# Moving the head norms, the residual scaling and one gate chunk in the second block of a two-block transformer kernel

## The edit

HELD becomes 22, so the chunks of slots 22, 23 and 24, all of gates, are held, and the scan stands one chunk earlier; the last transposed operand ("k") is turned in slot 21 beside "b". The last group norm steps move one slot back. The queries' and keys' head norms are computed ahead of the slot's `low` (and ScalarE's root ahead of its `high`), and all of the scaling is VectorE's, in four pieces. GpSimd no longer scales the residual; VectorE does, two tiles in each of the four `w_out` slots.

```diff
-HELD = 23
+HELD = 22
...
-NATURAL_SLOT = {"v": 19, "a": 20, "b": 21, "k": 22}
+NATURAL_SLOT = {"v": 19, "a": 20, "b": 21, "k": 21}
...
# second_tensor
-            if s != HELD and s != HELD + 1:
+            if not HELD <= s <= HELD + 2:
                 evac_wait(pe, m, s)
...
         if s == 7:
             pe.wait_ge(m["spread_read"], 9)
-            pe.wait_ge(m["qk_scaled"], 2)
             for j in range(6):
+                if j in (0, 3):
+                    pe.wait_ge(m["qk_scaled"], 2 if j == 0 else 4)
...
# second_scalar
+        if s == 7:
+            act.wait_ge(m["mean_ready"], 9 + 1)
+            A(t.qk_stats[:, 1, :], t.qk_stats[:, 0, :], ACT.Sqrt).then_inc(m["root_ready"], 1)
         if s not in (HELD - 2, HELD - 1):
...
-        if s == HELD + 1:
+        if s == ATT_OUT2:
             act.wait_ge(m["out_done"], 1)
             A(t.rwkv[0][:], t.out2[:], ACT.Copy).then_inc(m["rwkv_high"], 1)
...
# second_vector
+    def qk_norms():
+        dve.wait_ge(m["chunk_squared"], 6)
+        S = lambda i: t.qk_stats[:, i, :] if i < 2 else t.head_stats[:, :, :].rearrange("p a b -> p (a b)")
+        do(V.tensor_scalar(S(0), S(0), 1.0 / HEAD, EPS, ALU.mult, ALU.add), m["mean_ready"])
+        dve.wait_ge(m["root_ready"], 9 + 1)
+        do(V.reciprocal(S(1), S(1)))
+        do(tt(S(2), S(1), S(1), ALU.mult))
+        do(tt(S(2), S(2), S(0), ALU.mult))
+        do(V.tensor_scalar(S(2), S(2), -0.5, 1.5, ALU.mult, ALU.add))
+        do(tt(S(1), S(1), S(2), ALU.mult))
+        for at in (0, 12):
+            for h in range(TT):
+                qk = t.qk[:, h, at * HEAD:(at + 12) * HEAD].rearrange("p (h e) -> p h e", e=HEAD)
+                tt(qk, qk, S(1)[:, h * 24 + at:h * 24 + at + 12].unsqueeze(2).to_broadcast([P, 12, HEAD]), ALU.mult).then_inc(m["qk_scaled"], 1)
...
+        if s == 7:
+            qk_norms()
         if s not in (HELD - 2, HELD - 1):
             low(q + 2)
...
-        if s == 7:
...
-            qk = t.qk[:, 0, :].rearrange("p (h e) -> p h e", e=HEAD)
-            tt(qk, qk, S(1)[:, 0:24].unsqueeze(2).to_broadcast([P, 24, HEAD]), ALU.mult).then_inc(m["qk_scaled"], 1)
...
-        if s == HELD + 1:
+        if s == HELD + 2:
             dve.wait_ge(m["stats_turned"], 1 + 1)
             do(tt(flat(t.out2[:]), psf[:, 3072:4096], flat(t.out2[:]), ALU.mult))
...
             do(last)
+        if s == ATT_OUT2:
             do(tt(t.out2[:], t.out2[:], t.bonus[:], ALU.add))
             do(tt(t.out2[:], t.out2[:], t.gate2[:], ALU.mult), m["out_done"])
...
+        if OUT2 <= s:
+            for k in (2 * (s - OUT2), 2 * (s - OUT2) + 1):
+                V.scalar_tensor_tensor(c.xT[:, k, :], c.xT[:, k, :], c.par2[:, PAR2["final"]][:, k:k + 1], t.r_mem[:], ALU.mult, ALU.mult).then_inc(m["x_gained"], 1)
...
# second_pool
-    pool.wait_ge(m["qk_inverse"], 1)
-    qk = t.qk[:, 1, :].rearrange("p (h e) -> p h e", e=HEAD)
-    G.tensor_tensor(qk, qk, t.qk_stats[:, 1, 24:48].unsqueeze(2).to_broadcast([P, 24, HEAD]), ALU.mult).then_inc(m["qk_scaled"], 1)
...
-            G.tensor_tensor(c.xT[:], c.xT[:], c.par2[:, PAR2["final"]].unsqueeze(2).to_broadcast([P, KT, SEQ]), ALU.mult).then_inc(m["x_gained"], 1)
-            pool.wait_ge(m["x_gained"], 1)
-            G.tensor_tensor(c.xT[:], c.xT[:], t.r_mem[:].unsqueeze(1).to_broadcast([P, KT, SEQ]), ALU.mult).then_inc(m["x_gained"], 1)
```

More of the change, by code:

```diff
@@ L1323, in second_scalar @@
             natural_taken(s - 1)
-        if s == 7:
-            act.wait_ge(m["mean_ready"], 9 + 1)
-            A(t.qk_stats[:, 1, :], t.qk_stats[:, 0, :], ACT.Sqrt).then_inc(m["root_ready"], 1)
         if s == 8:
@@ L1544, in second_vector @@
             else:
-                if e == HELD - 1:
+                if e == GATES2 + 5:
                     dve.wait_ge(m["loras_ready"], 2)
@@ L1669, in second_vector @@
             dve.wait_ge(m["chunk_used"], TOTAL)
-        dve.wait_ge(m["x_gained"], 2)
+        dve.wait_ge(m["x_gained"], 8)
         at = slice(2 * b, 2 * b + 2)
@@ L1686, in second_pool @@
         G.tensor_tensor(S, S, t.stats[:, u % 2, 2, 0:H].unsqueeze(2).to_broadcast([P, H, 768 // H]), ALU.mult).then_inc(m["probs_ready"], 1)
-        if u == 5:
-            pool.wait_ge(m["spread_read"], 9)
-            pool.wait_ge(m["natural_read"], 1)
-            G.tensor_tensor(c.xT[:], c.xT[:], c.par2[:, PAR2["final"]].unsqueeze(2).to_broadcast([P, KT, SEQ]), ALU.mult).then_inc(m["x_gained"], 1)
-            pool.wait_ge(m["x_gained"], 1)
-            G.tensor_tensor(c.xT[:], c.xT[:], t.r_mem[:].unsqueeze(1).to_broadcast([P, KT, SEQ]), ALU.mult).then_inc(m["x_gained"], 1)
 SLOTS = 64
@@ L2265 @@
               "lru_gates_read", "decay_done", "room_done", "room_root", "scanned", "lru_out", "lru_high", "lru_split", "merged", "merged_high", "merged_split",
-              "rate_done", "x_turned", "prepared", "second_here", "natural_read", "turned_read", "chunk_squared", "qk_scaled", "qk_inverse", "qk_turned",
+              "rate_done", "x_turned", "prepared", "second_here", "natural_read", "turned_read", "chunk_squared", "qk_scaled", "qk_turned",
               "q_taken", "k_taken", "gate2_done", "x_gained", "part_mixed", "mixed", "squashed", "loras_ready", "sigmoids", "gates_copied", "kk_sums",
```

## What the kernel has to compute

```python
h = rms_norm(x, norm1_gain)
p = h @ w_in
q, k, v, p_rwkv, p_gate = jnp.split(p, ...)
q = rms_norm(heads(q), q_norm_gain[:, None, :])   # 12 heads of 64, each normed by itself
k = rms_norm(heads(k), k_norm_gain[:, None, :])
...                                               # three dilated window attentions, merged
y_att = att.reshape(B, S, ATT_OUT_WIDTH) @ w_att_out
y_rwkv = rwkv7_time_mix(p_rwkv, ...)              # a scan over time, group norm, gate, output product
gates = jax.nn.sigmoid(p_gate)
mixed = gates[..., :D] * y_att + gates[..., D:] * y_rwkv
x = x + mixed @ w_out
x = x + hierarchical_moe(rms_norm(x, norm2_gain), ...)
```

## Where the time went without the edit

| | before |
| --- | --- |
| time, median of 3 | 2243.66 us (2243.16 to 2245.6) |
| the profiled execution's own time | 2243.74 us |
| span of the profiled execution | 2242.0 us |
| busy: TensorE / weight loads / VectorE / ScalarE / GpSimd | 95% / 82% / 51% / 35% / 13% |
| chain that ended last, by engine | PE 85%, DVE 7%, ACT 3%, POOL 2% |
| GpSimd scales the second half of the queries and keys (L1681) | 4.27 us, from 1413.55 us |
| VectorE scales the first half (L1580) | 1.76 us, from 1413.44 us |
| one `low` on VectorE (L690), that of 1409.23 us / of 1415.12 us | 2.29 / 4.85 us |
| GpSimd scales the residual (L1690, L1692) | 3.79 and 4.62 us, from 1487.59 us to 1496.1 us |
| one gate chunk on TensorE (L330, 48 matmuls, at 1674.79 us) | 5.85 us |

### One profiled run, no edit

How to read it: one execution, slowest core, us unless ns; L and a number is a source line. 1 busy time by engine, 2 the same in 40 slices (tenths; PEclk the granted TensorE clock), 3 DMA queues, 4 the chain that set the end, 5 groups by cost and what they waited for, 6 DMA issues and landing times.

```text
span 2242.0 us, 35903 instructions
## 1 busy us (share of the span) xinstructions
PE 2134.8 (95%) x15908; PEld 1839.0 (82%) x15908; DVE 1147.6 (51%) x1281; ACT 793.9 (35%) x926; POOL 283.8 (13%) x131
## 2 busy tenths in 40 slices
PE   6999999999999999999999999989988799999997
PEld 6999989999999999989999999888988444444442
DVE  6565556766556565555875556676765211111111
ACT  4443455644334443456544345444023100000000
POOL 4213020011112213020011111130000000000000
PEclk9999999999999999999999999999989799999999
DMA  6454433545445554433545455331016699999993
GB/s 234 171 196 174 165 114 131 184 155 206 178 184 188 186 198 169 151 132 132 183 155 196 184 187 202 135 113 57 1 59 285 261 426 425 425 424 425 425 426 157
DMA packets 61692, 470.75 MB, mean 210 GB/s; under 512 B 11232, under 2 KB 12256, under 8 KB 13280
## 3 DMA queue, kind: packets, MB, share of 16 engines
q1 hardware_dynamic: 61536, 468.43, 53.8%
HBM read 467.36 MB, written 1.05 MB: 209 GB/s over the span
## 4 chain that ended last, share of the span: by engine, by line
PE 85%; DVE 7%; ACT 3%; POOL 2%; issue 1%; DMA 0%; SPq 0%; DVEq 0%; ACTq 0%; POOLq 0%
PE psum L330 39%; PE psum L342 12%; PE psum L1837 10%; PE psum L1875 5%; PE psum L1110 3%; PE psum L1822 3%; PE psum L1855 2%; PE psum L1018 2%; PE psum L1156 2%; DVE weights_low L690 2%; ACT weights_high L542 1%; POOL probabilities L2253 1%; DVE inputs_a_low L694 1%; DVE inputs_b_low L694 1%; DVE mixed L1592 1%
## 5 line engine op out<-in xcount | busy, mean ns | idle before, releaser
L690 DVE TENSOR_TENSOR weights_low<-weights_raw,weights_high 128x2048 fp32r<-128x2048 f32 x246 | 575.1, 2341 | 328.4 <-ACT weights_high L542 327.8
L542 ACT ACTIVATE weights_high<-weights_raw 128x2048 fp32r<-128x2048 f32 x246 | 470.3, 1914 | 741.7 <-PE psum L330 462.0
L330 PE MATMUL psum<-inputs_a_high,weights_high 128*128 128x256 f32 x1744 | 502.2, 288 | 22.2 <-DVE weights_low L690 20.4
L330 PE MATMUL psum<-inputs_a_low,weights_high 128*128 128x256 f32 x1744 | 494.9, 284 | 0.0
L330 PE MATMUL psum<-inputs_a_high,weights_low 128*128 128x256 f32 x1744 | 494.5, 284 | 0.0
L330 PEld LDWEIGHTS psum<-inputs_a_high,weights_high 128*128 128x128 f32 x1744 | 336.0, 193 | 29.3 <-DVE weights_low L690 21.3
L330 PEld LDWEIGHTS psum<-inputs_a_low,weights_high 128*128 128x128 f32 x1744 | 336.2, 193 | 0.5
L330 PEld LDWEIGHTS psum<-inputs_a_high,weights_low 128*128 128x128 f32 x1744 | 335.9, 193 | 0.0
L330 PE MATMUL psum<-inputs_b_high,weights_high 128*128 128x256 f32 x896 | 257.0, 287 | 2.5 <-DVE inputs_b_low L694 2.2
L330 PE MATMUL psum<-inputs_b_low,weights_high 128*128 128x256 f32 x896 | 255.2, 285 | 0.0
L330 PE MATMUL psum<-inputs_b_high,weights_low 128*128 128x256 f32 x896 | 255.2, 285 | 0.0
(11 more groups left out here) (482 smaller groups left out, 2962.8 us busy)
## 6 DMA issues: line engine op xcount, KB each, us to landing
weights_raw<-in_stream_dram SPq DMA_DIRECT2D x245, 1024.0 KB, 4.8
gate_up<-in_experts_dram SPq DMA_DIRECT2D x64, 2048.0 KB, 19.2
down<-in_experts_dram SPq DMA_DIRECT2D x64, 1024.0 KB, 17.9
rel_bias<-in_bias_dram SPq DMA_DIRECT2D x1, 2304.0 KB, 8.3
memory_turned<-in_memT_dram SPq DMA_DIRECT2D x2, 1024.0 KB, 7.8
residual_turned<-in_xT_dram SPq DMA_DIRECT2D x1, 1024.0 KB, 6.8
out_dram<-residual SPq DMA_DIRECT2D x4, 256.0 KB, 2.0
gate_a_blocks<-in_wa_dram SPq DMA_DIRECT2D x4, 128.0 KB, 5.2
```

Of the source, the lines that this page charges most:

```text
L330: last = nc.tensor.matmul(ps[:, bank, f * SEQ:(f + 1) * SEQ], x, y, start=(k == 0 and n == 0 and f == 0), stop=(k == kt - 1 and n == 2), s ...
L542: nc.scalar.activation(t.high[:, q % NBUF, :], t.raw[:, q % NBUF, :], ACT.Copy).then_inc(m["high_done"], 1)
L690: V.tensor_tensor(t.low[:, q % NBUF, :], t.raw[:, q % NBUF, :], t.high[:, q % NBUF, :].bitcast(F32), ALU.subtract).then_inc(m["split_done" ...
```

## Timing with the edit

Change in run time: -0.69%.

| | before | after |
| --- | --- | --- |
| time, median of 4 | 2243.41 us (2241.76 to 2245.6) | 2229.22 us (2226.53 to 2231.8) |
| ratio to before | | 0.9931, 95% interval 0.9919 to 0.9944 |
| the profiled execution's own time | 2243.74 us | 2231.8 us |
| span of the profiled execution | 2242.0 us | 2229.7 us |
| busy: TensorE / weight loads / VectorE / ScalarE / GpSimd | 95% / 82% / 51% / 35% / 13% | 96% / 82% / 51% / 36% / 12% |

The kernel is 14.2 us faster by the medians. The profiled execution of after is the longest of its four, so its span shows 12.3 us.

What follows compares the result with a forecast made beforehand. TensorE was taken to bound the second block nearly everywhere, so the change is worth what it takes from TensorE's waits. The terms 3 + 9 + 5.5 = 17.5 us gave 2226 us, range 2219 to 2235 us.

Steps and rivals of the forecast that it cites:

- Residual, gain 9: VectorE's mixing steps freed of GpSimd's residual scaling: TensorE waits of 5.5 and 1.6 us and low clock go, gain 9 us.
- the clock term: Behind the 5.5 us wait TensorE runs at granted clock 0.55, 21 matmuls where 31 fit: about 2 us more.
- Norms, gain 3, with a new wait of nearly 2 us: Head norms: the 5.0 us wait for GpSimd's scaling goes, nearly 2 us of waiting comes at the last transposes, gain 3.
- Held chunk, gain 5.5, with a new wait of 2 to 3 us at the RWKV output product: 8.6 us hole ahead of the attention output takes 5.85 us of work; new wait 2 to 3 us, gain 5.5.
- The experts shift with the rest.: Experts behind the second block should move with the rest, as their loads start when the buffers come free.
- The way to the other side: Scan inputs not ready a chunk earlier, norms delaying the next chunks' splits: TensorE waits longer, 2252 us; slower given 0.03.

## Review

### Why the prediction was right, and which terms were mis-sized

The prediction was 2226 us: 2243.7 us less three gains, 3 at the head norms, 9 at the residual and 5.5 for the held chunk, 17.5 in all. The kernel went from 2243.41 to 2229.22 us, 14.2 us, inside the range of 2219 to 2235. The three mechanisms are the right ones; the first two terms were too large, by about 1 and 1.6 us, and of the third 1 us was lost to a lower clock in this trace.

The measured gain has two main causes of nearly the same size. The first is that VectorE and GpSimd no longer work on SBUF at the same time just ahead of an instruction of TensorE that waits for VectorE. With the residual's scaling moved from GpSimd to VectorE alone the kernel took 2238.33 us in place of 2244.44, and the stretch in which GpSimd had scaled went from 95.08 to 87.65 us. With two GpSimd instructions of the same output shape put back into the kernel after, which multiply by ones, it took 2235.87 us, and the stretch, 87.64 us without them, took 94.11. The second is the third gate chunk, which moved 5.7 us of TensorE's work from before the scan into a hole of 8.6 us behind it: alone it brought the kernel from 2244.44 to 2236.78 us. By the traces the first gave 7.4 us and the second 4.3 (with the other parts) to 5.3 (alone), which is the 5.7 us less what was given back behind the scan; by the times of the two kernels the second gave more (7.7 against 6.1 us), but their intervals, 5.2 to 10.8 and 3.8 to 9.4 us, overlap too far to rank them.

Step by step:

- "Residual, gain 9": without GpSimd beside them, six steps of VectorE that mix the RWKV inputs (`mixed`, 128x256) were to take far less than 11.33 us, and three things were to go with that, a wait of TensorE of 5.5 us, one of 1.6 us for the low-rank inputs that ScalarE squashes, and about 2 us of low clock. The gain was 7.4 us. The steps fell to 3.67 us, and the 5.5 us wait went, as did the low clock behind it (0.55 before in 1500 to 1504 us, 1.00 after in 1488 to 1494 us). The row that the clock term was read from, 21 matmuls in 4 us where 31 fit, gives only 1.3 us; but with the residual moved alone 7.4 us were won, 5.5 of them the wait, and the later wait grew by 0.2, which leaves 2.1 us: the term was right for the whole stretch of low clock. The mis-sized term is the 1.6 us wait for the squashed inputs, which was put down to VectorE's lateness and stayed, at 1.8 us. The chain that ended last in the kernel after shows why (start, us, what; pieces of it):

```profile
1480.43 5.75 PE psum L330 x48
...
1486.26 1.91 ACT weights_high L542
...
1489.25 2.20 DVE weights_low L690
1491.45 2.38 DVE mixed L1598 x6
...
1494.51 2.29 DVE weights_low L690
1496.81 1.20 DVE mixed L1598 x3
...
1499.76 0.64 ACT mixed L1357
```

  From TensorE's last matmul of slot 15 (a slot is the work on one weight chunk) at 1486.2 us this path needs 14.2 us, to 1500.4, for two weight splits, nine mixing steps, parts of the attention, a table load and the squashing; TensorE's own work of slots 16 and 17 with the attention's transposes between them needs 12.5 (TensorE is there at 1498.7 us). GpSimd does nothing in this time, so the wait is what this chain is longer than TensorE's work. One wait that ended late because of another was counted as if both had one cause.

- "Norms, gain 3, with a new wait of nearly 2 us": the head norms ahead of the weight split and all on VectorE were to end a wait of 5.0 us for GpSimd and to bring one for the reading of the turned queries. The gain was 2.1 us. The new wait is there and measures 3.3 us; this is the mis-sized term. It ends with a step of VectorE (1418.28 us), and the 20 transposes ahead of it take 2.34 us at full clock, where the 24 of before took 4.60 us, so TensorE comes early and waits longer. The low clock, which the prediction left out of this term, moved: before it lay on the transposes, after on the chunk behind them (stretches: us, busy us and instructions of PE, PEld, DVE, ACT, POOL, granted clock, DMA share, GB/s; first the kernel before, then the kernel after):

```profile
1418.00:1423.00 5.00, 5.00 (x30) 5.00 (x30) 4.32 (x7) 1.35 (x4) 0.00 (x0) 0.64 0.35 131
```

```profile
1412.90:1418.20 5.30, 2.09 (x20) 1.85 (x17) 5.30 (x6) 4.12 (x7) 0.00 (x0) 0.97 0.33 104
1418.20:1421.20 3.00, 2.88 (x14) 2.88 (x15) 1.63 (x5) 0.84 (x2) 0.00 (x0) 0.50 1.01 418
1421.20:1427.60 6.40, 6.40 (x53) 6.15 (x52) 0.00 (x0) 1.44 (x1) 0.00 (x0) 0.99 0.12 50
```

  Behind the wait TensorE runs 3 us at 0.50, its lower level of 1.2 GHz. The 24 transposes now take 3.45 us in two parts, 1.15 less, and the next chunk takes 6.62 us in place of 5.74, 0.9 more; with 1.7 us less of waiting that makes 2.0 of the 2.1 us. The Trainium skill, in TensorE: Matmul & The Clock Gate, What's actually happening, says that the clock gate has two states, 1.2 and 2.4 GHz, and that idleness sets the lower one; the 0.50 behind a wait of 3.3 us agrees.

- "Held chunk, gain 5.5, with a new wait of 2 to 3 us at the RWKV output product": a third gate chunk was to stand behind the scan in place of before it. Before the scan 5.7 us were won, the hole of 8.6 us shrank to 1.1, and the new wait measures 2.4 us. Behind the scan 1.4 us were given back in this trace. With the chunk held alone it was 0.4 us, so of the 1.4 about 1 us is no part of the mechanism: the first chunk behind the scan took 6.53 us with a granted clock of 0.50 and 0.70 at its start, and 5.75 us at 1.00 with the chunk held alone.

- "The experts shift with the rest." They did: 518.8 and 519.2 us from the w_out product to the last residual update.

- The way to the other side, a scan whose inputs are not ready a chunk earlier and splits delayed by the norms, did not come: TensorE's wait at the first step of the scan (L1110, for `natural`) is 1.2 us after and was 1.1 before, and the head norms won 2.1 us.

### What to carry to other kernels

Before work is given to GpSimd because it is free, look at what VectorE does in the same stretch: an instruction group of VectorE that takes several times its usual time beside a busy GpSimd row is the sign, and it costs only where TensorE then waits. In this kernel a serial chain (the group norm behind the scan) wanted independent work held for it; count how many chunks the hole takes, and what the chain's last steps then collide with. When several waits stand in a row, take each one's own chain from its start before adding them up; the later one may not hang on the cause of the first.

### What the runs showed of the hardware that was not expected

VectorE is not slowed down by a share; it stands still for whole GpSimd instructions. The view of the line of the mixing steps in the kernel before and in the one with the multiplication by ones gives the shortest, median and longest duration in ns:

```profile
L1592 DVE SCALAR_TENSOR_TENSOR mixed<-rwkv_in,params,mixed x15: 466/472/4780, 1486.2 to 1507.2; 128x256 f32<-128x256 f32 x15
```

```profile
L1598 DVE SCALAR_TENSOR_TENSOR mixed<-rwkv_in,params,mixed x15: 468/473/3822, 1485.2 to 1505.2; 128x256 f32<-128x256 f32 x15
```

Most take 0.47 us. The longest takes 4.78 us beside a GpSimd instruction of 4.62, and 3.82 us where GpSimd's two take 7.53 together. In the kernel before, three of the first six are long, 1.69, 3.8 and 4.78 us, one beside each of three GpSimd instructions in a row, and the other three take 0.47. It works the other way as well. In the kernel before, timelines of GpSimd and VectorE:

```profile
1444.82 1.47 POOL L1686 TENSOR_TENSOR probabilities<-probabilities,soft_stats 128x768 f32<-128x768 f32 x1 [6.46 <-DVE soft_stats L1555]
...
1484.05 3.57 POOL L1686 TENSOR_TENSOR probabilities<-probabilities,soft_stats 128x768 f32<-128x768 f32 x1 [6.51 <-DVE soft_stats L1555]
```

```profile
1484.01 2.29 DVE L690 TENSOR_TENSOR weights_low<-weights_raw,weights_high 128x2048 fp32r<-128x2048 f32 x1
```

The same GpSimd instruction takes 1.47 us in one place and 3.57 where VectorE began a 2.29 us subtraction 0.04 us ahead of it: 2.1 us more. All four of the six such instructions that took 3.57 or 3.58 us in that kernel had the subtraction begin 0.04 or 0.05 us ahead of them, and the two of 1.47 us had none. The Trainium skill, SBUF — State Buffer, Who interferes with whom, says that a VectorE instruction with two inputs in SBUF contends with a GpSimd instruction that reads SBUF, and that what starts first holds the shared ports to its end. The rows agree in both directions. In the kernel before GpSimd works from 1484.05 to 1496.1 us with gaps of under 0.1 us, and of the six steps that start at 1486.22 the last ends at 1497.55.

The clock behind a wait differs between executions that wait alike. Two kernels have the same code around the RWKV output product and both wait 2.4 us there. The kernel after (first fence), and the one with the multiplication by ones (second):

```profile
1682.60:1687.00 4.40, 4.36 (x26) 4.39 (x27) 3.86 (x4) 0.37 (x1) 0.00 (x0) 0.68 0.14 26
```

```profile
1690.50:1695.00 4.50, 4.50 (x38) 4.50 (x39) 4.01 (x4) 0.32 (x1) 0.00 (x0) 1.00 0.15 36
```

The one starts 26 matmuls in 4.4 us, the other 38 in 4.5. The stretch from the output sums to the w_out product was between 47.2 and 49.3 us over the six traces and kernels with the same code there differ by as much as 1.2 us (49.31 and 48.07), from how fast the same matmuls ran, so a microsecond of difference there says nothing about an edit.
